# Modulation sums by TensorE, norms in chunks over three engines, a store in four parts, in a two-layer hybrid trunk

## The diff under test

TensorE now forms the next layer's sections: for each `next` item, eight products with a 128x32 weight tile (`crow`) that is zero except for one column, which holds that chunk of silu(c). They accumulate in bank 6, between the `mod` handover and the retention scores; GpSimd keeps only the pooling. The norms go by chunks: VectorE reports each updated chunk of x, ScalarE squares it, TensorE adds it to the sum; afterwards VectorE normalises a chunk, ScalarE scales and shifts it, and TensorE takes it up, with the chunk as the outer loop of the first projection item and of the router. The root and reciprocal of a layer's first norm are formed before the loop (layer one) or before the end of the layer ahead. The first loads into the second ring wait for the sum of squares in place of the updated x. The output goes out in four parts, with the copies shared by ScalarE and VectorE.

```diff
...
-N_PE = N_MIX - N_MOD - 8
+N_PE = N_MIX - N_MOD
...
+        crow = sb("crow", [P, DC, 2 * ROW_TILE - 1])
...
-        modr = L1[:, 0, :]
+        modr, nextr = L1[:, 0, :], L1[:, 1, :]
...
-                        elif kind == "next":
-                            sp.wait_ge(S["next_used"], m + 1)
                         else:
-                            sp.wait_ge(mix_used, l * N_PE + {"in": 0, "out": N_IN, "shared": N_IN + N_OUT}[kind] + m + 1)
+                            before = {"in": 0, "next": N_IN, "out": N_IN + 8, "shared": N_IN + 8 + N_OUT}[kind]
+                            sp.wait_ge(mix_used, l * N_PE + before + m + 1)
...
                             elif round0:
 
                                 if j == 0 and u == 0:
-                                    sp.wait_ge(S["x_updated"], 1)
+                                    sp.wait_ge(S["sumsq_ready"], 1)
...
-            for n in range(NT):
-                sp.wait_ge(S["store_copied"], 2 * n + 2)
-                sp.dma_start(out[0, n * P:(n + 1) * P, :], xtok[:, n, :]).then_inc(S["stored"], 16)
-            sp.wait_ge(S["stored"], 16 * NT)
+            for b in range(4):
+                sp.wait_ge(S[("store_copied", "store_copied_too")[b % 2]], b // 2 + 1)
+                sp.dma_start(out[0, b // 2 * P:b // 2 * P + P, b % 2 * 512:b % 2 * 512 + 512],
+                             xtok[:, b // 2, b % 2 * 512:b % 2 * 512 + 512]).then_inc(S["stored"], 16)
+            sp.wait_ge(S["stored"], 16 * 4)
...
-                pool.wait_ge(mix_used, l * N_PE + N_IN)
-                for m in range(8):
-                    w = mix_wait(pool, l, "next", m)
-                    pool.sem_inc(S["sync_steps"], 1)
-                    if m == 0:
-                        nc.gpsimd.tensor_scalar(nextsum, w, ccol[:, 0:1], None, ALU.mult).then_inc(S["next_used"], 1)
-                    else:
-                        nc.gpsimd.tensor_scalar(w, w, ccol[:, m:m + 1], None, ALU.mult).then_inc(gchain, 1)
-                        pool.wait_ge(gchain, m)
-                        nc.gpsimd.tensor_tensor(nextsum, w, nextsum, ALU.add).then_inc(S["next_used"], 1)
+                pool.wait_ge(S["p_copied"], N_IN)
                 nc.gpsimd.memset(wsumA[:, :, 0:8], 0.0).then_inc(gchain, 1)
                 nc.gpsimd.memset(wsumB[:, :, 0:8], 0.0).then_inc(gchain, 1)
-                pool.wait_ge(S["p_copied"], N_IN)
-                pool.wait_ge(gchain, 9)
+                pool.wait_ge(gchain, 2)
...
+            nc.scalar.activation(sh[:, 0:DC, :], xT[:, :, :], ACT.Square).then_inc(S["first_squares"], 1)
+            act.wait_ge(S["first_mean"], 1)
+            root(rstd[:, :], "first_rms")
+
+            def square(c, told):
+
+                act.wait_ge(S["x_updated"], told)
+                nc.scalar.activation((sh if told <= DC else hT)[:, c, :], xT[:, c, :], ACT.Square)\
+                  .then_inc(S["squares_ready"], 1)
+
+            def modulate(k):
+
+                for c in range(DC):
+                    act.wait_ge(S["normed"], DC * k + c + 1)
+                    nc.scalar.activation(hT[:, c, :], hT[:, c, :], ACT.Identity, scale=gs[:, k, c:c + 1],
+                                         bias=modv[:, 24 * k + c:24 * k + c + 1]).then_inc(S["h_ready"], 1)
...
-                nc.scalar.activation(sh[:, 0:DC, :], xT[:, :, :], ACT.Square).then_inc(S["squares_ready"], 1)
+                modulate(0)
...
-                act.wait_ge(S["mean_ready"], 1)
-                root(rstd[:, :], "rms_ready")
...
+                act.wait_ge(S["next_handed"], l * 4 + 5)
+                copy(nextr, bank[6][:, 0:T], "next_handed")
+                act.wait_ge(S["next_handed"], l * 4 + 7)
+                turned_sums(6, T, 2, nextmod).then_inc(S["next_handed"], 1)
...
-                act.wait_ge(S["x_updated"], 1)
-                nc.scalar.activation(hT[:, :, :], xT[:, :, :], ACT.Square).then_inc(S["squares_ready"], 1)
-                act.wait_ge(S["mean_ready"], 2)
+                for k in range(DC):
+                    square(k, k + 1)
+                act.wait_ge(S["mean_ready"], 1)
                 root(rstd[:, :], "rms_ready")
+                modulate(1)
...
+                for k in range(DC):
+                    square(k, DC + k + 1)
+                act.wait_ge(S["mean_ready"], 2)
+                root(rstd[:, :], "rms_ready")
                 layer_end(act, l)
-            nc.scalar.activation(hT[:, :, :], xT[:, :, :], ACT.Square).then_inc(S["fin_squares"], 1)
-            act.wait_ge(S["fin_mean"], 1)
-            root(rstd[:, :], "fin_rms")
-            for b in range(4):
+            for b in (0, 2):
...
-            def rms(l_count, k):
-
-                dve.wait_ge(S["sumsq_ready"], l_count)
-                tell(v.tensor_scalar(rstd[:, :], bank[2 if k == 0 else 4][:, 0:T], 1.0 / D, EPS, ALU.mult, ALU.add),
-                     "mean_ready")
-                dve.wait_ge(S["rms_ready"], l_count)
+            def rms(count, b):
+
+                dve.wait_ge(S["sumsq_ready"], count)
+                tell(v.tensor_scalar(rstd[:, :], bank[b][:, 0:T], 1.0 / D, EPS, ALU.mult, ALU.add), "mean_ready")
+                dve.wait_ge(S["rms_ready"], count)
                 link(v.reciprocal(rstd[:, :], rstd[:, :]))
-                link(v.tensor_tensor(hT[:, :, :], xT[:, :, :], rstd[:, :].unsqueeze(1).to_broadcast([P, DC, T]), ALU.mult))
-
-            def modulate(k, told):
+
+            def normalise():
 
                 for c in range(DC):
-                    last = v.tensor_scalar(hT[:, c, :], hT[:, c, :], gs[:, k, c:c + 1],
-                                           modv[:, 24 * k + c:24 * k + c + 1], ALU.mult, ALU.add)
-                tell(last, told)
+                    tell(v.tensor_tensor(hT[:, c, :], xT[:, c, :], rstd[:, :], ALU.mult), "normed")
...
+            v.tensor_scalar(crow[:, :, ROW_TILE - 1:ROW_TILE], small[:, 0:8].unsqueeze(2), 0.5, None, ALU.mult)
...
+                if k == 6:
+                    dve.wait_ge(S["first_sums"], 1)
+                    tell(v.tensor_scalar(rstd[:, :], bank[2][:, 0:T], 1.0 / D, EPS, ALU.mult, ALU.add), "first_mean")
             dve.wait_ge(S["silu_c"], 20 + DC)
+            dve.wait_ge(S["first_rms"], 1)
+            tell(v.reciprocal(rstd[:, :], rstd[:, :]), "silu_c")
...
-                rms(1, 0)
-                modulate(0, "h_ready")
+                normalise()
...
                         c = 2 * i + j
                         last = v.scalar_tensor_tensor(xT[:, c, :], bank[4 + i][:, j * T:j * T + T],
                                                       modv[:, 16 + c:17 + c], xT[:, c, :], ALU.mult, ALU.add)
-                tell(last, "x_updated")
-
-
-                rms(2, 1)
-                modulate(1, "h_ready")
+                        tell(last, "x_updated")
+
+
+                dve.wait_ge(S["x_updated"], DC)
+                rms(1, 0)
+                normalise()
...
                 for c in range(DC):
                     last = v.scalar_tensor_tensor(xT[:, c, :], bank[c // 2][:, c % 2 * T:c % 2 * T + T],
                                                   modv[:, 40 + c:41 + c], xT[:, c, :], ALU.mult, ALU.add)
-                link(last)
+                    tell(last, "x_updated")
+                rms(2, 4)
                 layer_end(dve, l)
 
 
             chain[0] = 0
-            dve.wait_ge(S["fin_sums"], 1)
-            tell(v.tensor_scalar(rstd[:, :], bank[4][:, 0:T], 1.0 / D, EPS, ALU.mult, ALU.add), "fin_mean")
-            dve.wait_ge(S["fin_rms"], 1)
-            link(v.reciprocal(rstd[:, :], rstd[:, :]))
             for c in range(DC):
-                last = v.scalar_tensor_tensor(hT[:, c, :], xT[:, c, :], col("fg", c), rstd[:, :], ALU.mult, ALU.mult)
-            tell(last, "fin_scaled")
+                tell(v.scalar_tensor_tensor(hT[:, c, :], xT[:, c, :], col("fg", c), rstd[:, :], ALU.mult, ALU.mult),
+                     "fin_scaled")
+            for b in (1, 3):
+                dve.wait_ge(S["store_full"], b + 1)
+                tell(v.tensor_copy(xtok[:, b // 2, 512:1024], bank[b][:, :]), "store_copied_too")
...
-            def sumsq(b, told, src=hT):
-                for k in range(DC):
-                    last = mm(bank[b][:, 0:T], K("ones"), src[:, k, :], k == 0, k == DC - 1)
-                last.then_inc(S[told], 1)
+            def sumsq(b, k, src, told=None):
+
+                ins = mm(bank[b][:, 0:T], K("ones"), src[:, k, :], k == 0, k == DC - 1)
+                if told:
+                    ins.then_inc(S[told], 1)
...
+            pe.wait_ge(S["first_squares"], 1)
+            for k in range(DC):
+                sumsq(2, k, sh, "first_sums" if k == DC - 1 else None)
...
-                pe.wait_ge(S["squares_ready"], 1)
-                sumsq(2, "sumsq_ready", sh)
-
-                pe.wait_ge(S["h_ready"], 1)
                 for i in range(N_IN):
                     n = min(2, PC - 2 * i)
```

(125 more changed lines are left out.)

## The program it belongs to

```python
D_MODEL, SEQ, DEPTH, N_EXPERTS, TOP_K = 1024, 256, 2, 64, 8

def rms_norm(x, g):
    y = x * lax.rsqrt(jnp.mean(x * x, -1, keepdims=True) + NORM_EPS)
    return y * g

mod = jnp.einsum('bd,ldm->lbm', jax.nn.silu(c), w_ada) + b_ada[:, None, :]      # 6 sections of D per layer
for l in range(DEPTH):
    shift1, scale1, gate1, shift2, scale2, gate2 = jnp.split(mod[l][:, None, :], 6, axis=-1)
    h = rms_norm(x, norm1_g[l]) * (1.0 + scale1) + shift1
    p = h @ w_in[l]                                   # 25 chunks of 128 columns
    y_rwkv, y_ret, y_pool = ...                       # RWKV-7 time mixing, retention (rotary q, k), causal pooling
    x = x + gate1 * (jnp.concatenate([y_rwkv, y_ret, y_pool], -1) @ w_out[l])
    h = rms_norm(x, norm2_g[l]) * (1.0 + scale2) + shift2
    y = moe_ffn(h, ...)                               # router, top 8 of 64 SwiGLU experts, one shared expert
    x = x + gate2 * y
return rms_norm(x, final_g)
```

## The kernel as it stood

| | |
|---|---|
| median of 3 runs | 1866.98 us (1865.96 to 1870.83) |
| profiled execution | 1865.55 us, span 1863.5 us |
| TensorE busy | 1640.2 us, 88% |
| VectorE busy | 628.6 us, 34% |
| ScalarE busy | 361.1 us, 19% |
| GpSimd busy | 170.2 us, 9% |
| DMA | 528.05 MB, mean 283 GB/s |

### Its profile

How to read it: one execution, slowest core, us unless ns; L and a number is a source line. 1 busy time by engine, 2 the same in 40 slices (tenths; PEclk the granted TensorE clock), 3 DMA queues, 4 the chain that set the end, 5 groups by cost and what they waited for, 6 DMA issues and landing times.

```text
span 1863.5 us, 28228 instructions
## 1 busy us (share of the span) xinstructions
PE 1640.2 (88%) x11471; PEld 1203.3 (65%) x11471; DVE 628.6 (34%) x1104; ACT 361.1 (19%) x655; POOL 170.2 (9%) x56
## 2 busy tenths in 40 slices
PE   2896599799999999999977965997999999999995
PEld 1685597666666666666546855876666666666664
DVE  4586765411111111111225858654111111111112
ACT  1021101122222222222120311011222222222212
POOL 0006920000000000000000069100000000000000
PEclk8998799799999999999998987997999999999998
DMA  9694301289999999996658842012999999999951
GB/s 385 234 333 151 102 23 46 91 362 416 417 409 388 403 393 398 382 399 245 241 185 308 311 158 91 23 46 91 405 416 417 406 387 401 397 392 400 400 200 81
DMA packets 128042, 528.05 MB, mean 283 GB/s; under 512 B 11302, under 2 KB 51052, under 8 KB 86380
## 3 DMA queue, kind: packets, MB, share of 16 engines
q1 hardware_dynamic: 123808, 525.47, 71.8%
q10 hardware_dynamic: 4172, 1.68, 0.4%
HBM read 526.07 MB, written 1.05 MB: 283 GB/s over the span
## 4 chain that ended last, share of the span: by engine, by line
PE 81%; DVE 8%; DMA 5%; ACT 3%; issue 1%; ACTq 1%; SPq 0%; PEld 0%; DVEq 0%; PEldq 0%
PE bank L1179 80%; ACT scratch L493 3%; DMA ring<-in_w_in 2%; DMA scratch<-in_w_ada 2%; PE bank L1182 1%; DMA ring<-in_we_up 1%; DVE scratch L912 1%; DVE scratch L881 1%; ACTq L521 1%; DVE scratch L933 1%; DVE scratch L930 1%; DVE scratch L931 1%; DVE hT L744 1%; DVE hT L739 0%; DVE scratch L886 0%
## 5 line engine op out<-in xcount | busy, mean ns | idle before, releaser
L1179 PE MATMUL bank<-scratch 128*64 128x256 f32 (+6 forms) x4104 | 522.0, 378 | 74.9 <-DVE scratch L933 37.5
L1179 PEld LDWEIGHTS bank<-scratch 128*64 128x64 f32 (+2 forms) x4104 | 344.8, 160 | 238.8 <-issue 80.6
L1179 PE MATMUL bank<-ring,scratch 128*64 128x256 f32 (+1 forms) x2800 | 380.7, 427 | 4.9 <-DMA ring<-in_we_up 3.4
L493 ACT COPY scratch<-bank 128x512 f32<-128x512 f32 (+3 forms) x291 | 161.5, 561 | 1027.0 <-PE bank L1179 982.0
L1179 PEld LDWEIGHTS bank<-ring,scratch 128*64 128x64 f32 x2800 | 199.6, 138 | 166.1 <-issue 82.7
L1179 PE MATMUL bank<-hT,ring 128*128 128x256 f32 x1184 | 264.2, 383 | 27.3 <-DVE hT L744 20.1
L1179 PEld LDWEIGHTS bank<-hT,ring 128*128 128x128 f32 x1184 | 226.3, 192 | 62.3 <-issue 20.8
L1100 DVE SCALAR_TENSOR_TENSOR y_lower<-bank,scratch,y_upper 128x512 fp32r<-128x512 f32 x128 | 96.1, 751 | 358.8 <-ACT y_upper L661 358.8
L1090 DVE TENSOR_REDUCE scratch<-bank 64x1 f32<-64x2 f32 x64 | 9.7, 151 | 392.0 <-PE bank L1179 392.0
L661 ACT ACTIVATE y_upper<-bank,scratch 128x512 fp32r<-128x512 f32 x128 | 87.9, 687 | 268.1 <-PE bank L1179 268.1
L1179 PE MATMUL bank<-onehots_turned,y_upper 128*128 128x256 f32 x512 | 126.1, 284 | 3.1 <-DVE y_lower L1100 3.1
(11 more groups left out here) (204 smaller groups left out, 1074.8 us busy)
## 6 DMA issues: line engine op xcount, KB each, us to landing
ring<-in_we_gate SPq DMA_DIRECT2D x70, 1024.0 KB, 8.1
ring<-in_we_up SPq DMA_DIRECT2D x70, 1024.0 KB, 12.0
ring<-in_we_down SPq DMA_DIRECT2D x70, 1024.0 KB, 9.6
scratch<-in_we_gate SPq DMA_DIRECT2D x64, 1024.0 KB, 8.5
scratch<-in_we_up SPq DMA_DIRECT2D x64, 1024.0 KB, 12.5
scratch<-in_we_down SPq DMA_DIRECT2D x64, 1024.0 KB, 10.1
ring<-in_w_ada SPq DMA_DIRECT2D x48, 1024.0 KB, 9.8
ring<-in_w_in SPq DMA_DIRECT2D x24, 1024.0 KB, 9.1
```

The source lines that it names most:

```text
L493: nc.scalar.copy(out_, in_).then_inc(S[told], 1)
L1179: return nc.tensor.matmul(out_, lhsT, rhs, start=start, stop=stop, **kw)
```

## Measured

New time over old: 0.9564, so faster.

The kernel after takes 1787.03 us (median of 4 runs, 1781.67 to 1792.7), the kernel before 1868.88 us (1865.96 to 1870.83) beside it: ratio 0.9564, 95% interval 0.953 to 0.9597. It is faster by 4.4%, some 82 us. The profiled execution after has a span of 1779.9 us at a mean granted clock of 0.969; two others of its executions had 0.964 (1787.15 us) and 0.960 (1792.7 us), so the profiled one is at the fast end, and differences between single traces carry a few us of clock.

The account below looks back on a forecast made before the run. TensorE bounds most of the span, but waits through VectorE and for norms bound the stretches touched. Mixers 42, middle norms 20, layer starts 20 and end 6 sum to 88 us gained: 1779 us, range 1767 to 1793.

Parts of the forecast that it names:

- Why the sections pay: Rotation and masks: VectorE instructions with both inputs on-chip take 3.8 to 4.95 us beside GpSimd's summing, against 0.55 us.
- Mixers: Rotation, retention scores and masks in each layer: 21 us gained per layer, 42 us in all.
- The scores: Start of the retention scores, layer one: near 173 us instead of 177.7, not at 167; 5 us gained.
- The masks: Mask instructions on VectorE after the scores: 15 us gained per layer without GpSimd summing beside them.
- From the masks to the last updates of x: Stretch after the masks: 1 us gained per layer from the later sum that is gone.
- Middle norm: Last update of x to router, 16 us before: 10 us gained per layer; about 4 us of mean, table load, root, reciprocal remain.
- The experts are not touched: Expert stage after the router: its loads stand clear of the middle norm's gain.
- Layer one's start: First projection of layer one: begins at about 44 us instead of 57.3, gaining 12 us after a slower clock.
- Layer two's start: Norm ahead of layer two's projection: 8 us gained, with weight loads starting 5 us later and projection at their pace.
- The end: After the last x: square, sums and root shrink and the store is split, gaining 6 us.
- The other side: Before the scores: late section loads make TensorE stand 45 us per layer, about 1868 us; chance within 0.3% 0.02.
- The sum: Whole kernel: 42 + 20 + 20 + 6 = 88 us gained, so 1779 us; chance of faster 0.97.

## Review

### Why the prediction was right, and where its terms were off

The forecast was 1779 us, 88 us less than before, with a range of 1767 to 1793; measured were 1787.03 us, and the sum read between the two traces is 83.6 us.

**Main cause.** Two things of comparable weight, each shown alone. With only the sections moved to TensorE the kernel took 1830.11 us, ratio 0.9787, 39.8 us faster: VectorE no longer stands behind GpSimd, and in its trace 12 mask instructions of layer one that filled 21.5 us fill 6.2. With only the chunked norms, the early roots and the split store it took 1817.81 us, ratio 0.9736, 49.4 us faster: TensorE no longer waits for whole norms, and in the middle of layer one it starts the router 6.5 us after the start of the last updates of x where it started 16.1 us after it. How those 49.4 us divide between chunks, roots and store is read from the traces alone.

**Why the sections pay: right.** The claim was that VectorE instructions with both inputs in on-chip memory stand while GpSimd sums. With the sections left on TensorE and GpSimd given 15 long instructions per layer that nothing needs, the kernel took 1818.43 us, 29 us above the kernel after (each set against the kernel before that ran beside it, some 7 us to each side), and single mask instructions went from 0.55 to 3.97 us. With the same work cut into quarters it took 1794.13 us and no mask took over 1.39 us. The Trainium skill, "SBUF — State Buffer", section "SBUF: two separate sides", says that VectorE, when it reads two SBUF inputs, and a GpSimd instruction that reads SBUF lock a shared port pair for a whole instruction, and that the other one blocks. These runs agree in the length of the holds, which end within 1.3 us of the recorded end of GpSimd's instruction, and in that eight masks with one input in PSUM took 3.99 us beside a running GpSimd, the same as without it.

**Mixers, forecast 21 us in each layer.** Measured 20.5 and 17.4. The forecast added up 5 us ahead of the scores, 15 at the masks and 1 from a sum that is gone; all three missed, and that layer one came out so near is partly luck, as +4.1 at the masks made up for -2.0 and -2.6 elsewhere.

- The scores were to start 5 us sooner: it was 3.0 and 1.7. The eight chunks took 7.5 us in layer one, near the forecast 7.7, but TensorE waited 3.1 us for the last two loads, where the forecast start of 173 left room for about 1.5 (from the end of the modulation handover at 162.8, with 7.7 and 1 us of work). In layer two it waited 3.2 us and then also ran slowly: the last chunk took 1.66 us in place of 1.07.
- The masks were to give 15 us and gave 19.1 and 17.2. 15.3 of it are the holds (21.5 us for 12 instructions before, 6.2 after), which the forecast had right. The rest, 3.8 and 1.9 us, was gained between the start of the scores and the first of these masks, by TensorE work that had run at the low clock: the first 24 score products took 3.52 us at a granted clock of 0.50 in the kernel before, after TensorE had stood 14.9 us, and 1.93 us at 1.00 after in layer one. In layer two they still took 3.52 us at 0.50 after, and that layer gained less.
- From the masks to the last updates of x a gain of 1 us was forecast, as TensorE no longer sums GpSimd's result there. The kernel after is 1.6 and 1.5 us slower instead. 0.9 us of it, in each layer, comes of the chunked norm itself: the sums of the first two squared chunks stand ahead of the last projection item, and the last updates come 3.46 us after those ahead of them in place of 2.59. The rest goes with a lower granted clock in the second half of the stretch, 0.87 against 0.93 in layer one and 0.90 against 1.00 in layer two. The lower clock belongs to the sections' part of the change: with only the sections moved it was 0.87 and 0.90 too, with only the norms changed 1.00 and 1.00.

**Middle norm, forecast 10 us in each layer.** Measured 9.6 and 9.3, or 8.7 and 8.5 if the 0.9 us just named are charged to it. Of the 6.5 us that remain, 2.7 are the last updates with their squares and sums, which do not hide; 2.7 are mean, root and reciprocal (1.76 us), less than the 4 us forecast, which had a table load among them that neither trace has on this path; 1.1 are the first chunk.

**The experts are not touched: right.** The lead is 43.4 us at the router and 43.3 at the end of the first layer, 75.1 and 75.3 in the second. What the stages ahead gain passes through the experts undiminished.

**Layer one's start, forecast 12 us.** Measured 13.3. The first product came 13.6 us sooner (57.26 to 43.69), and the slower clock that the forecast took 1 us off for did not come: over the first 9 us of products the granted clock was 0.83 after and 0.81 before.

**Layer two's start, forecast 8 us: off by 2.9.** Measured 5.1. The first product came 52.9 us sooner (985.94 to 933.07), of which 43.3 was lead already there, so 9.6 us were won; 4.5 us were given back in the projection. The norm now precedes the clearing of the semaphores, and the first weight load was issued 8.5 us after the start of the last updates of x (917.58 to 926.08), against 4.3 us before (960.91 to 965.24). TensorE waited 7.2 us for loads in this projection against 4.1 before, the longest time 3.3 us, for the third item; that is 3.1 of the 4.5 us, and 1.3 more is that it was busy for longer at the same products. The forecast had seen the later loads and took off too little. This is read from the traces; a kernel with the loads issued ahead of the clearing wasn't tried.

**The end, forecast 6 us.** Measured 8.3. The first transpose starts 8.5 us after the last updates of x began, where it started 17.9 us after it (1771.75 and 1856.40): 9.4 us won. It starts on the first scaled chunk, where all eight had to be scaled before (3.26 us). From there to the end the kernel after takes 1.1 us longer, with the split store in that part.

**The other side.** It said that TensorE might stand 45 us per layer ahead of the scores for late loads. It stood 1.62 and 1.47 us in layer one, 1.72 and 1.52 us in layer two.

**The sum.** The terms missed by -3.6 (mixers of layer two), -2.9 (start of layer two), -1.1 (norms), -0.5 (mixers of layer one), +1.3 (start) and +2.3 (end), about 4.5 us in all. The other 3 to 4 us by which the median stands above the forecast lie between executions: the same kernel took 1781.67 to 1792.7 us at clocks of 0.969 to 0.960.

### What to carry to other kernels

Look in the timeline for one line whose instructions have two durations with nothing between (0.55 and 4.85 us here), and see what GpSimd runs at those moments. An engine far off the chain can be what stretches it, and then moving its work to the busiest engine of all pays, if that engine has a gap there (TensorE stood 14.9 us ahead of the retention scores in the kernel before). If long GpSimd work must stay, cut it into short instructions: the same idle work in quarters brought a loss of 29 us down to 7, which is within the noise of none.

A norm between two TensorE stages is cheap to shorten in chunks (16.1 us became 6.5 here), but its sums take a place in TensorE's order of work and can delay the products behind them (0.9 us here). And whatever is moved ahead of a barrier also delays what starts behind the barrier, here the weight loads of the next layer.

### What was not expected of the hardware

- VectorE came free before the recorded end of GpSimd's scaling: with GpSimd started at 184.11 us and VectorE at 184.93 us in the kernel with the 15 idle instructions, VectorE ended at 188.80 and GpSimd at 190.12 us. GpSimd's spans are rough, so which of the two is inexact stays open.
- A GpSimd scaling of 128x2048 took 5.44 us, longer than an addition of two tensors of that shape (4.50 us) and than a subtraction of a tensor from itself (3.60 us).
- Short GpSimd instructions hold VectorE too: the pooling's 128x512 additions beside the rotation stretched a 0.68 us instruction to 1.75 us in the kernel after. It cost nothing, as TensorE was at the sections.
- The kernel after had a higher granted clock from the scores to the masks (0.91 and 0.87 in the two layers, against 0.67 and 0.67), but a lower one in the stretch up to the output projection (0.87 against 0.93, and 0.90 against 1.00), though TensorE does slightly less work there. The shorter masks are not the reason: with the 15 idle GpSimd instructions, which hold the masks again, the clock of that stretch was 0.87 and 0.85. The kernels with the lower clock have in common that TensorE forms the sections before the scores and no longer sums GpSimd's result at the start of this stretch, where the sum (1.07 us) stood right behind a 2.1 us wait for VectorE. Whether that is the reason is open.
